# Masking future keys: a minimum on VectorE in PSUM instead of a matmul with an identity

### What is the reference?

```python
def _stick_breaking_attention(q, k, v):
    ...
    for blk in range(n_blocks):
        ...
        z = jnp.einsum('bhqd,bhkd->bhqk', qb, kb)
        t_pos = q0 + jnp.arange(Q_BLOCK)[:, None]
        s_pos = jnp.arange(kv_len)[None, :]
        strict = s_pos < t_pos
        neg_log_keep = jnp.where(strict, jax.nn.softplus(z), 0.0)
        after = lax.cumsum(neg_log_keep, axis=3, reverse=True) - neg_log_keep
        log_w = jax.nn.log_sigmoid(z) - after
        w = jnp.where(strict, jnp.exp(log_w), 0.0)
        outs.append(jnp.einsum('bhqk,bhkd->bhqd', w, vb))
    ...

def reference(x, w_in, conv_w, w_out, ln_gain, ln_bias):
    h_res = x
    for layer in range(DEPTH):
        proj = jnp.einsum('bsd,de->bse', h_res, w_in[layer])
        b_c, c_c, h_c, z_c, q, k, v, z_a = jnp.split(proj, 8, axis=-1)
        conv_out = jax.nn.silu(z_c) * _short_conv(b_c, c_c, h_c, conv_w[layer])
        attn_out = jax.nn.silu(z_a) * _stick_breaking_attention(q, k, v)
        mix = jnp.concatenate([conv_out, attn_out], axis=-1)
        sub = jnp.einsum('bse,ed->bsd', mix, w_out[layer])
        h_res = _layer_norm(DEEPNORM_ALPHA * h_res + sub, ln_gain[layer], ln_bias[layer])
    return h_res
```

### Which lines change?

The two matmuls with `root_id` that opened each step's sum are gone, and the first products of the scores open it themselves. A VectorE minimum with `limit` (a very negative number where the key is hidden, a very large one elsewhere) is run in place in PSUM on the first 16 queries of each head: 128x128 elements in the first 8 steps and 128x64 in the other 16. The clamp waits for it. `limit` is made once on VectorE by three small operations instead of one cast; GpSimd makes no `root_id`.

```diff
@@ scores(n), TensorE
-                for parity in range(2):
-                    mm(seen_by(arg[n % 2][:, :], n, parity)[:, :, 0:RUN], root_id[:, :], future[:, 0:len(pairs), :],
-                       start=True, stop=False, skip_group_check=True)
                 for i, (a, c) in enumerate(((k_hi, q_hi), (k_hi, q_lo), (k_lo, q_hi))):
...
-                                      c[rows_h, pair, first_query:OWN], start=False, stop=(i == 2),
+                                      c[rows_h, pair, first_query:OWN], start=(i == 0 and at == 0), stop=(i == 2),
                                       skip_group_check=True)
                 last.then_inc(z_ready, 1)
@@ start of the attention, TensorE
                         pe.wait_ge(consts_done, N_CONSTS)
-                        pe.wait_ge(future_done, 1)
@@ VectorE
+            def hide_future(n):
+                own_block = seen(arg[n % 2][:, :], n)[:, :, 0:RUN]
+
+                dve.wait_ge(z_ready, n + 1)
+                if n == 0:
+                    dve.wait_ge(limit_done, 3)
+                nc.vector.tensor_tensor(own_block, own_block, limit[:, 0:2 * len(pairs_of(n)), :], ALU.min)\
+                    .then_inc(hidden_done, 1)
+
             def clamp(n):
 
-                dve.wait_ge(z_ready, n + 1)
+                dve.wait_ge(hidden_done, n + 1)
...
                     dve.wait_ge(small_loaded, 32)
-                    nc.vector.tensor_copy(future[:, :, :], future_f32[:, :, :]).then_inc(future_done, 1)
+                    for parity in range(2):
+                        heads = slice(parity * PAIRS, (parity + 1) * PAIRS)
+                        nc.vector.tensor_scalar(limit[:, heads, :], future_f32[:, :, :], -UNSEEN / 2, NO_LIMIT,
+                                                ALU.add, ALU.mult).then_inc(limit_done, 1)
+                    dve.wait_ge(limit_done, 2)
+                    nc.vector.tensor_scalar(limit[:, :, :], limit[:, :, :], ROOT * UNSEEN, None, ALU.max)\
+                        .then_inc(limit_done, 1)
...
                 if slot == -1:
                     for n in range(2):
+                        hide_future(n)
                         clamp(n)
...
                 if n + 2 < NS:
+                    hide_future(n + 2)
                     clamp(n + 2)
@@ GpSimd
-            nc.gpsimd.affine_select(out=root_id[:, :], in_=root_id[:, :], compare_op=ALU.not_equal, fill=ROOT, **below)\
-                .then_inc(consts_done, 1)
```

More of the change, by code:

```diff
@@ L54 @@
 UNSEEN = -60000.0
+NO_LIMIT = 1e30
 CARRY_MAX = 1024.0
@@ L406, in layer_program @@
         tri = sb("tri", [PART, PART], F16)
-        root_id = sb("root_id", [PART, PART], F16)
         future_f32 = sb("future_f32", [PART, PAIRS, RUN], F32)
-        future = sb("future", [PART, PAIRS, RUN], F16)
+        limit = sb("limit", [PART, HEADS, RUN], F32)
         ones = sb("ones", [PART, QUAD], F16)
@@ L435, in layer_program @@
         consts_done = sem("consts_done")
-        small_loaded, future_done = sem("small_loaded"), sem("future_done")
+        small_loaded, limit_done = sem("small_loaded"), sem("limit_done")
         raw_loaded = [sem(f"raw_loaded{i}") for i in range(RAW)]
@@ L443, in layer_program @@
         z_ready, arg_ready = sem("z_ready"), sem("arg_ready")
+        hidden_done = sem("hidden_done")
         min_done, exp1_done, ln_done = sem("min_done"), sem("exp1_done"), sem("ln_done")
@@ L461, in layer_program @@
         block = ctx.enter_context(nc.Block())
-        N_CONSTS = 11
+        N_CONSTS = 9
         def bank(u):
@@ L1197, in _ @@
         def _(pool):
-            fills = [(ones_row, 1.0), (tri[:, :], -ROOT), (root_id[:, :], 0.0), (p_id[:, :], 0.0), (ones[:, :], 1.0),
+            fills = [(ones_row, 1.0), (tri[:, :], -ROOT), (p_id[:, :], 0.0), (ones[:, :], 1.0),
                      (p_bias[:, :], math.log(P_SCALE)), (eps[:, :], LN_EPS), (w_scale[:, :], W_SCALE)]
```

### What does the profiler show before the change?

The page is one execution under the profiler, slowest core; times in us unless marked ns, Lnnn a source line. Parts: engine busy times, 40 slices in busy tenths (PEclk is TensorE's granted clock), DMA queues, the critical chain, the costliest instruction groups (busy, mean ns, idle before and its releaser), DMA issues.

```text
span 336.9 us, 6602 instructions; the slowest of 8 cores (334.6 to 336.9 us)
## 1 busy us (share of the span) xinstructions
PE 320.2 (95%) x2842; PEld 216.0 (64%) x2842; DVE 205.7 (61%) x269; ACT 186.0 (55%) x252; POOL 52.2 (15%) x52
## 2 busy tenths in 40 slices
PE   5599999999999999999999899999999999999991
PEld 2378645854488857688885487546866577774440
DVE  2546464656742474463475585477778989688066
ACT  3445254446644566556648665955767667665221
POOL 3200000000011101012101101112421132332202
PEclk9599999999999999999999999999999999999997
DMA  6788466651440121212321641220133512000003
GB/s 150 183 234 256 147 237 216 163 185 64 160 156 2 62 75 53 62 42 87 126 78 50 187 132 58 62 65 17 48 125 126 190 63 64 2 1 2 0 0 125
DMA packets 11837, 34.15 MB, mean 101 GB/s; under 512 B 1568, under 2 KB 3104, under 8 KB 11808
## 3 DMA queue, kind: packets, MB, share of 16 engines
q1 hardware_dynamic: 11808, 33.73, 31.7%
HBM read 32.68 MB, written 1.05 MB: 100 GB/s over the span
## 4 chain that ended last, share of the span: by engine, by line
PE 88%; DVE 4%; DMA 4%; SPq 1%; issue 0%; POOL 0%; ACT 0%; DVEq 0%
PE proj L677 69%; PE arg L735 5%; PE arg L706 4%; PE o_acc L764 4%; DMA raw<-in_w_blocks_dram 4%; PE sums L730 3%; PE arg L802 2%; SPq L575 1%; DVE stats L1154 1%; DVE sp_lo L1023 1%; DVE raw L1150 1%; DVE raw L1164 1%; POOL w_hi L1226 0%; DVE w_lo L987 0%; PE arg L700 0%
## 5 line engine op out<-in xcount | busy, mean ns | idle before, releaser
L677 PE MATMUL proj<-w_hi,xt_hi 128*128 128x256 f16 x256 | 71.2, 278 | 6.8 <-DVE w_lo L987 6.8
L1216 POOL TENSOR_TENSOR wt_lo<-wt,wt_hi 128x640 f16<-128x640 f32 (+11 forms) x24 | 38.5, 1603 | 236.9 <-ACT wt_hi L904 236.9
L677 PE MATMUL proj<-w_lo,xt_hi 128*128 128x256 f16 x256 | 71.1, 278 | 0.0
L677 PE MATMUL proj<-w_hi,xt_lo 128*128 128x256 f16 x256 | 71.1, 278 | 0.0
L677 PE MATMUL proj<-xo_hi,w_hi 128*128 128x256 f16 (+1 forms) x192 | 53.3, 278 | 0.0
L677 PE MATMUL proj<-xo_hi,w_lo 128*128 128x256 f16 (+1 forms) x192 | 53.2, 277 | 0.0
L677 PE MATMUL proj<-xo_lo,w_hi 128*128 128x256 f16 (+1 forms) x192 | 53.2, 277 | 0.0
L987 DVE SCALAR_TENSOR_TENSOR w_lo<-raw,w_hi 128x1024 f16<-128x1024 f32 (+2 forms) x45 | 46.2, 1047 | 10.6 <-ACT w_hi L831 8.1
L677 PE MATMUL proj<-xt_hi,w_hi 128*128 128x512 f16 x128 | 48.6, 380 | 0.0
L677 PE MATMUL proj<-xt_lo,w_hi 128*128 128x512 f16 x128 | 48.5, 379 | 0.0
L677 PE MATMUL proj<-xt_hi,w_lo 128*128 128x512 f16 x128 | 48.5, 379 | 0.0
(11 more groups left out here) (115 smaller groups left out, 470.1 us busy)
## 6 DMA issues: line engine op xcount, KB each, us to landing
raw<-in_w_blocks_dram SPq DMA_DIRECT2D x28, 512.0 KB, 4.6
raw<-in_x_blocks_dram SPq DMA_DIRECT2D x14, 512.0 KB, 4.0
raw<-in_w_out_dram SPq DMA_DIRECT2D x8, 512.0 KB, 4.0
raw<-in_x_own_dram SPq DMA_DIRECT2D x4, 288.0 KB, 3.3
raw<-in_w_blocks_dram SPq DMA_DIRECT2D x8, 128.0 KB, 4.0
raw<-in_w_blocks_dram SPq DMA_DIRECT2D x4, 256.0 KB, 6.7
raw<-in_x_own_rows_dram SPq DMA_DIRECT2D x2, 512.0 KB, 5.1
out_dram<-raw SPq DMA_DIRECT2D x4, 256.0 KB, 2.1
```

Of the source, the lines that this page charges most:

```text
L677: last = mm(proj[bank(u)][:, cols], lhs, rhs, start=start, stop=stop, skip_group_check=True)
L1216: nc.gpsimd.tensor_tensor(seen(wt_lo[:, n % 2, :], n), seen(wt[:, :], n), seen(wt_hi[:, n % 2, :], n), ALU.subtract).then_inc(wtl_done, 1)
```

### What were the times without the change?

| what | value |
|---|---|
| time of the profiled execution | 338.95 us |
| its span, first to last instruction, slowest core | 336.9 us |
| PE busy | 320.2 us, 95% |
| DVE busy | 205.7 us, 61% |
| ACT busy | 186.0 us, 55% |
| POOL busy | 52.2 us, 15% |
| chain that ended last, share of PE | 88% |
| chain that ended last, share of DVE | 4% |
| granted TensorE clock, mean of the slowest core | 0.978 |

### Faster or slower?

Faster: a run takes 0.55% less time than it did.

Over 20 timed runs of each, the kernel after takes a median of 338.07 us and the kernel before 340.44 us. In a few runs of either kernel the cores of one die ran slower and the time was over 360 us; the ratios, intervals and mean spans here leave such runs out. The ratio of the two kernels is 0.9945, with a 95% interval of 0.9924 to 0.9966. The change makes the kernel faster by 0.55%; on the 339.15 us of before that is 1.9 us (1.2 to 2.6), a time of 337.3 us.

The account below looks back on a forecast made before the run. The prediction took TensorE to bound the kernel: 2.9 us gained there less 0.7 us for VectorE's minima gave 2.2 us off 339.15. With a little held back for later splits it said 337.2 us, range 335.9 to 339.1.

Parts of the forecast that it names:

- a little held back: On VectorE's later splits, which can make new waits: a small unsized allowance between 2.2 us off 339.15 and the predicted 337.2 us.
- The direction: Whole kernel: faster; chance 0.56 of over 0.5% faster, 0.37 of within 0.5%, 0.07 of over 0.5% slower.
- the range: Whole kernel: a time between 335.9 and 339.1 us, around 337.2 us.
- the bottleneck: Where the change acts: TensorE bounds the kernel, busy for 95% of the span and 88% of the chain of waits.
- 2.9 us that TensorE gains: Mask matmuls in 24 steps: 0.16 us at eight, 0.13 at sixteen, 3.4 us in all; 2.9 left after 0.02 a step.
- 0.7 us that VectorE's minima take back: Late steps: 0.25 us at the last clamp and split, about as much at one or two others; 0.5 to 0.7 us.
- The step that failed first: From first mask matmul to scores: the gap counted as gain, less 0.02 us a step for the first half-height weight load.
- The step that failed second: VectorE's 24 minima: about 6.5 us, nearly all off the path, but 0.5 to 0.7 us lost at the late steps.
- The feared outcome: Between 255 and 310 us, full VectorE's added 0.25 us a step delays ten steps' sums: 341.0 us; over 0.5% slower: 0.07.

### Why was the forecast near, with two of its terms wrong?

I forecast 337.2 us, a gain of 2.2 us less a little held back. The runs gave 0.55% less time (0.34 to 0.76%), 337.3 us on the 339.15 us of before. The direction, the range and the bottleneck held: TensorE sets the time, and the change works by what it takes off TensorE. The sum was made of two terms, 2.9 us that TensorE gains and 0.7 us that VectorE's minima take back. Both were too large, and their errors partly cancel; the traces show a gain of 1.3 us and not 2.2. That the forecast came within 0.1 us of the timed figure is luck.

**The main cause.** The two mask matmuls of each of the attention's 24 steps left TensorE. From the start of the last projection to the start of the first score (medians over the eight cores), seven of the first eight steps became 0.058 us shorter: 0.312 us instead of 0.370 after a projection of 512 columns, 0.205 instead of 0.263 after one of 256. Fifteen of the other sixteen, whose mask matmuls had 32 columns and not 64, became 0.041 us shorter, as from 0.246 to 0.205 us after 256 columns. Two steps gained more. The scores of step 1 follow those of step 0 directly; the mask over 128 rows between two groups of 64 rows had cost 0.255 us, all of which went. At step 12 TensorE waits 0.85 us for VectorE, and the whole 0.134 us from mask to scores went. Seven times 0.058, 0.255, fifteen times 0.041 and 0.134 make 1.41 us. Against that, TensorE's way from the last projection to the matmuls that sum the softplus terms grew by 0.06 us at step 20 and by 0.04 us at step 22. The rest is 1.31 us, and the last triangular products come just that much earlier, counted from the last projection ahead of the first scores: 238.82 us instead of 240.12 (1.31 before rounding). With the mask matmuls put back beside the minima this stretch took 240.14 us, and the kernel stood at 1.0005 times the time of before (0.9981 to 1.0029). So the removal of the matmuls is the whole of what the traces show. The timed runs allow 1.2 to 2.6 us; what they may hold above 1.3 us no row shows.

**The step that failed first: what a removed matmul gives back.** I read 0.16 and 0.13 us from the mask's start to the scores' start as its cost, and kept back only 0.02 us a step because the first weight load over 64 rows must hide behind a projection. It doesn't hide: it starts with its own product, where a load over 128 rows starts with the product before. The mask matmuls of 64 or 32 columns take only some 0.03 or 0.02 us each (half of 0.058 or 0.041); about 0.1 us of the gap is what TensorE pays here when products follow on from 128 rows to 64. Without the mask that pause stands between the projections and the scores. Two runs show it. With the scores of the kernel after computed over 128 rows the pause vanished: 0.109 us instead of 0.205 after a projection of 256 columns. With the mask matmuls of the kernel before cut to 64 rows it moved ahead of the mask: 0.205 us before it, 0.039 after it. Where TensorE stood waiting anyway, at step 12, the pause didn't show: the first product came 1.122 us after the last projection, over 128 rows (the mask) or over 64 (the scores). The term that I gave as 2.9 us measured 1.4 us. The Trainium skill, TensorEngine Tiling (Array Packing), Key Properties, says that changing the tiling mode, and not just the tile, drains TensorE. The traces agree that such a change costs time, 0.096 us each; whether that is a drain or the load that starts late, they don't tell.

**The step that failed second: what the minima take back.** The minimum was sized well: the 24 take 6.1 us of VectorE, 0.29 to 0.30 us each on 128x128 elements and 0.22 to 0.23 on 128x64, where I had 0.29 and 0.2. (With 0.05 us a handover these make 6.7 us and not the 6.5 that I gave.) I was right that nearly all of it is hidden, since VectorE idles 35 us ahead of them. But I charged 0.5 to 0.7 us for the late steps, and the kernel paid about 0.1: the 0.06 us of step 20 and the 0.04 of step 22. At step 22 TensorE does wait for VectorE, for the subtraction that makes the low half of the softplus terms (the low split). It ends about 1.01 us after GpSimd's subtraction beside it, whenever it starts: it took 2.77 us before, and 2.55 us when the minimum made it start 0.27 us later. With no mask of either kind the split took 2.74 us, TensorE's way to those sums was as long as with the minimum (0.94 us), and the ratio to the kernel before was 0.9941 (0.9913 to 0.9968), beside 0.9945 with the minima. In that kernel the 0.06 us of step 20 were gone, but step 19 took 0.12 us more. The 0.04 us that the wait grew equals TensorE's own gain at the scores of step 23: it came back as waiting, since GpSimd's subtraction starts 0.04 us later after the scores than before. That this subtraction is what holds the split is read from the traces; no run moved it alone. But in all six kernels measured and on each of their cores the split of step 22 ends 1.01 to 1.02 us after it, though it starts 0.1 to 0.9 us after it and takes 2.79 to 2.00 us. The Trainium skill, GPSIMD Engine Reference, Specifications, has GpSimd's interfaces to SBUF as shared with VectorE, with contention where a VectorE instruction has two SBUF inputs. The split is such an instruction, and at 128x960 elements it takes 2.0 to 2.8 us beside GpSimd's subtraction, against 1.15 us eight steps earlier in the kernel before, where GpSimd is idle.

**The feared outcome.** A slower kernel at 341.0 us would have needed waits of TensorE at ten late sums, with the gap ahead of the scores left as it was. Most of that gap did stay. But at the sums there was one wait, 0.7 us, where there had been one of 0.6, beside the 0.06 us of step 20.

### What carries over to other kernels?

Before a small matmul is moved off TensorE, look at its tile shape and at that of its neighbours. The distance from its start to the next one's start may be mostly a change of shape that the neighbours need anyway; only its columns are then saved, unless it stood between two groups of one shape, where two changes go with it (0.255 us here, against 0.041 to 0.058 elsewhere), or behind a wait (0.134 us here). And a shift of 0.27 us ahead of an instruction that ends with another engine's work cost nothing here, so a late wait has to be followed to what really ends it before it is charged to the new instruction.

### What did the runs show of the hardware that I had not expected?

- The change of height costs about the same in both directions: 0.096 us beyond the columns from 128 rows to 64, and 0.093 us from 64 to 128. The latter is a difference at step 19, where a product of 128 rows and 128 columns follows a score of 192 columns: after 0.175 us in the kernel after, after 0.082 with the scores over 128 rows.
- A change in width costs as much. With the scores over 128 rows, the value products, whose weights are 64 columns wide and not 128, still came 0.203 us after the last score at step 23, some 0.096 us beyond its 256 columns.
- Two mask matmuls over 64 rows with 32 columns took 0.039 us to the first score, and 0.02 us of a step in the end, so a small matmul that brings no change of shape is nearly free.
